# A hybrid encoder layer on eight cores: the last dense part in offset halves, with its weights over dead keys and values

## The diff under test

- Slot 3 gets an order of its own, `last_units`. All `wo` come first, with the transposes of tiles 0 and 1 among them. The queries are computed for 256 tokens at a time (`qh`): those of tiles 0 and 1, then those of tiles 2 and 3 between the scores of the first tiles. The first six units of the up-projection are computed in two halves of 256 tokens (`uph` for the first, `up` for the second).
- In slot 3 ScalarE makes the 16-bit copies of the normed tiles, in place of VectorE.
- Slot 3 has two output buffers (`OTL`) in memory attention, the second over keys that are no longer used.
- After three weights of slot 3, its weights go through seven further slots over the dead keys and values (`WSX`), from the end of attention on and once the first norm's gain and bias are loaded.
- Some semaphore names are shared; this orders nothing anew.

```diff
+    WSX = [VS[:, 8 * j:8 * j + 8, :] for j in range(4)] + [KT[:, j, :].rearrange("p (a b) -> p a b", a=8) for j in range(1, 4)]
+    OTL = [OT, KT[:, 0, 0:1024].rearrange("p (a b) -> p a b", a=8)]
...
+    W_LAST0 = min(WI[k] for k in WI if k[0] == 3)
+    W_SLOT = [i % 3 if i < W_LAST0 else (i % 3 if i < W_LAST0 + 3 else 3 + (i - W_LAST0 - 3) % 7) for i in range(len(WL))]
+    W_PREV = [max((j for j in range(i) if W_SLOT[j] == W_SLOT[i]), default=None) for i in range(len(WL))]
...
+    UP_HALF = [(ch, wh) for ch in range(3) for wh in ("a", "g")]
+
+    def last_units():
+
+        def wo(k):
+            return [("wo", k, 0)] + ([("t1", k - 2)] if k > 1 else []) + ([("ln1b", k - 1)] if k else []) + [("wo", k, 1), ("ln1", k)]
+
+        def q(h, lo, hi):
+            return [("qh", f, h) for f in range(lo, hi)]
+
+        def both(kind, li):
+            return [(kind, li, 0), (kind, li, 1)]
+
+        out = wo(0) + wo(1) + wo(2) + wo(3) + q(0, 0, 4) + [("t1", 2), ("ln1b", 3)] + q(0, 4, 8) + [("t1", 3)]
+        out += q(1, 0, 2) + both("ms", 0) + q(1, 2, 4) + both("ms", 1) + both("sm", 0) + q(1, 4, 7) + [("pt", 0)] + both("sm", 1) + q(1, 7, 8)
+        out += both("mo", 0) + [("pt", 1)] + both("ms", 2) + [("om", 0, 0)] + both("mo", 1) + both("sm", 2) + [("om", 0, 1)] + both("ms", 3)
+        out += [("pt", 2), ("ln2", 0), ("om", 1, 0)] + both("mo", 2) + both("sm", 3) + [("ln2b", 0), ("om", 1, 1), ("pt", 3), ("ln2", 1), ("om", 2, 0)]
+        out += both("mo", 3) + [("ln2b", 1), ("t2", 0), ("om", 2, 1), ("ln2", 2), ("om", 3, 0), ("ln2b", 2), ("t2", 1), ("om", 3, 1), ("ln2", 3)]
+        out += [("uph",) + u for u in UP_HALF[0:4]] + [("t2", 2), ("ln2b", 3)] + [("uph",) + u for u in UP_HALF[4:6]] + [("t2", 3)]
+        rest = [u for _, u in dense_units(3)]
+        return out + rest[rest.index(("up", 0, "a")):]
...
-    PLAN += [("d", 3) + u for _, u in dense_units(3)]
+    PLAN += [("d", 3) + u for u in last_units()]
...
+            elif kind == "qh":
+                h = a[1]
+                if li == 0:
+                    for t in (2 * h, 2 * h + 1):
+                        pe.wait_ge(*done("l1T", s, t))
+                feature_rows(("qm", s, li, h), (s, "w_q", li // 4), li % 4, 256 * h, 256)
...
+            elif kind == "uph":
+                ch, wh = a
...
+                b = claim(ring_, "u", s, wh, ch)
+                pe.wait_ge(*w_ready(s, wh, ch // 4))
+                for kc in range(8):
+                    pe.matmul(PS[:, b, 0:256], wslot(s, wh, ch // 4)[:, kc, ch % 4 * 128:(ch % 4 + 1) * 128], XT[:, kc, 0:256], start=kc == 0, stop=kc == 7)
...
+        j = W_PREV[i]
+        if j is None:
+            return [full("o", 3, 3), after("lnb", 3, 0)] if W_SLOT[i] >= 3 else []
+        waits = [full(*w_last.get(j, ("none",)))]
...
+            elif kind in ("ln1b", "ln2b") and s == 3:
...
+                act.activation(out=XB[xb_slot[job]][:, :], in_=X[:, li, :], func=AF.Identity).then_inc(*mark("xba", *job))
...
-                if pos and not misc and order[pos - 1] != 4:
-                    act.wait_ge(*full("w_om", s, order[pos - 1], 1))
-                dst = OTM if misc else OT
+                back = 2 if s == 3 else 1
+                if pos >= back and not misc and order[pos - back] != 4:
+                    act.wait_ge(*full("w_om", s, order[pos - back], 1))
+                dst = OTM if misc else OTL[li % 2 if s == 3 else 0]
```

More of the change, by code:

```diff
@@ L59, in after @@
     def after(self, *key):
-        if self.final:
-            assert key in self.final, key
-        name, v = self.final.get(key, (str(key[0]), 1))
+        if not self.final:
+            return None, 1
+        name, v = self.final[key]
         return self.sem(name), v
@@ L310, in build_program @@
     w_last = {}
+    W_LAST0 = min(WI[k] for k in WI if k[0] == 3)
+    W_SLOT = [i % 3 if i < W_LAST0 else (i % 3 if i < W_LAST0 + 3 else 3 + (i - W_LAST0 - 3) % 7) for i in range(len(WL))]
+    W_PREV = [max((j for j in range(i) if W_SLOT[j] == W_SLOT[i]), default=None) for i in range(len(WL))]
     W_SLOT0 = len([1 for w in WL if w[0][0] == 0])
     def wslot(*key):
-        w, ncols = WS[WI[key] % 3], WL[WI[key]][4]
+        w, ncols = (WS + WSX)[W_SLOT[WI[key]]], WL[WI[key]][4]
         if ncols == 512:
@@ L320, in w_ready @@
         i = WI[key]
-        return after("%s%d" % (("w" if key[0] == 0 else "ws") if WL[i][5] else "wc", i % 3), i)
+        return after("%s%d" % (("w" if key[0] == 0 else "ws") if WL[i][5] else "wc", W_SLOT[i]), i)
     def tiles_of(s):
@@ L630, in mixed_second @@
                 tokens_by("d", WIN[cb], lambda kc: XMT[:, kc, :], (nm,), NM)
-            pe.wait_ge(*after("mkbf"))
+            pe.wait_ge(*after("kbf", "m"))
             b = claim("d", "mkT")
             transposes(b, KBM, 4, NM).then_inc(*full_mark("mkT"))
-            pe.wait_ge(*after("mqbf"))
+            pe.wait_ge(*after("qbf", "m"))
             b = claim("d", "mqT")
@@ L889, in dense @@
         def dense(s, kind, *a):
+            a = tuple(a)
             ring_ = "d3" if s == 3 else "d"
@@ L935, in dense @@
                 job = ({"t1": "l1T", "t2": "l2T"}[kind], s, li)
-                pe.wait_ge(*after("xbn", *job))
+                pe.wait_ge(*after("xba" if s == 3 else "xbn", *job))
                 b = claim(ring_, *job)
@@ L950, in dense @@
                 for f in range(8):
-                    pe.wait_ge(*done("qmm" if misc else "qm", s, f))
+                    pe.wait_ge(*(done("qm", s, f, li // 2) if s == 3 else done("qmm" if misc else "qm", s, f)))
                 pe.wait_ge(*after("mkt"))
@@ L987, in dense @@
                     pe.wait_ge(*done("mo", s, li, half))
-                src = OTM if misc else OT
+                src = OTM if misc else OTL[li % 2 if s == 3 else 0]
                 token_rows(("w_om", s) + a, lambda kc: src[:, kc, 0:rows], (s, "w_om", a[1]), rows)
@@ L1000, in dense @@
                 ins.then_inc(*full_mark("um", wh, pg))
+            elif kind == "uph":
+                ch, wh = a
+                if (ch, wh) == UP_HALF[0]:
+                    for t in range(2):
+                        pe.wait_ge(*done("l2T", s, t))
+                b = claim(ring_, "u", s, wh, ch)
+                pe.wait_ge(*w_ready(s, wh, ch // 4))
+                for kc in range(8):
+                    pe.matmul(PS[:, b, 0:256], wslot(s, wh, ch // 4)[:, kc, ch % 4 * 128:(ch % 4 + 1) * 128], XT[:, kc, 0:256], start=kc == 0, stop=kc == 7)
+            elif kind == "up" and s == 3 and a in UP_HALF:
+                ch, wh = a
+                if (ch, wh) == UP_HALF[0]:
+                    for t in range(2, 4):
+                        pe.wait_ge(*done("l2T", s, t))
+                b = bank("u", s, wh, ch)
+                for kc in range(8):
+                    ins = pe.matmul(PS[:, b, 256:512], wslot(s, wh, ch // 4)[:, kc, ch % 4 * 128:(ch % 4 + 1) * 128], XT[:, kc, 256:512],
+                                    start=kc == 0, stop=kc == 7)
+                ins.then_inc(*full_mark("u", s, wh, ch))
+                w_last[WI[s, wh, ch // 4]] = ("u", s, wh, ch)
             elif kind == "up":
@@ L1034, in w_free @@
     def w_free(i):
-        waits = [full(*w_last.get(i - 3, ("none",)))] if i >= 3 else []
-        if 3 <= i < W_SLOT0 + 3 and WL[i - 3][5]:
-            waits.append(after("wb%d" % ((i - 3) % 3), i - 3))
+        j = W_PREV[i]
+        if j is None:
+            return [full("o", 3, 3), after("lnb", 3, 0)] if W_SLOT[i] >= 3 else []
+        waits = [full(*w_last.get(j, ("none",)))]
+        if j < W_SLOT0 and WL[j][5]:
+            waits.append(after("wb%d" % (j % 3), j))
         return waits
@@ L1207, in mixed_root @@
             act.wait_ge(*after("rom"))
-            squares(T3, NM, 0, "mss")
-            ret_rstd(NM, 0, "mro")
+            squares(T3, NM, 0, "ss", "m")
+            ret_rstd(NM, 0, "mro", "m")
         def mixed_trans():
@@ L1330, in dense @@
                 norm({"ln1": 0, "ln2": 2, "ln3": 4}[kind], 64 if kind == "ln3" and misc else rows)
+            elif kind in ("ln1b", "ln2b") and s == 3:
+                idx = {"ln1b": 0, "ln2b": 2}[kind]
+                job = (("l1T", "l2T")[idx // 2], s, li)
+                act.wait_ge(*full(*xb_prev[job]))
+                act.wait_ge(*after("normed", s, idx, li))
+                act.activation(out=XB[xb_slot[job]][:, :], in_=X[:, li, :], func=AF.Identity).then_inc(*mark("xba", *job))
             elif kind in ("t1", "t2"):
@@ L1335, in dense @@
                 copy(QMT[:, li, 0:512], PS[:, bank("qm", s, li), :], "qm", s, li)
+            elif kind == "qh":
+                h = a[1]
+                copy(QMT[:, li, 256 * h:256 * h + 256], PS[:, bank("qm", s, li, h), 0:256], "qm", s, li, h)
             elif kind == "qm":
@@ L1563, in mixed_second @@
         def mixed_second():
-            rope(("mrk",), ("mk",), KBM, "mkbf", NM)
-            rope(("mrq",), ("mq",), QB[0], "mqbf", NM)
+            rope(("mrk",), ("mk",), KBM, "kbf", NM, "m")
```

(11 more changed lines are left out.)

## The computation

```python
    mix = jnp.concatenate([ro, so], axis=-1) @ w_o
    x = layer_norm(DN_ALPHA * x + mix, ln1_g, ln1_b)
    x = layer_norm(DN_ALPHA * x + memory_attention(x, mem_k, mem_v, w_q_mem, w_o_mem), ln2_g, ln2_b)
    f, conv_state = conv_ffn(x, conv_past, w_up, conv_w, conv_b, w_down)
    x = layer_norm(DN_ALPHA * x + f, ln3_g, ln3_b)
...
def memory_attention(x, mem_k, mem_v, w_q, w_o):
    q = split_heads(x @ w_q, MEM_HEADS)
    s = jnp.einsum('bhtd,bhmd->bhtm', q, mem_k.astype(q.dtype)).astype(jnp.float32) * (MEM_DH ** -0.5)
    p = jax.nn.softmax(s, axis=-1).astype(x.dtype)
    o = jnp.einsum('bhtm,bhmd->bhtd', p, mem_v.astype(x.dtype))
    return merge_heads(o) @ w_o
...
def conv_ffn(x, conv_past, w_up, conv_w, conv_b, w_down):
    t = x.shape[1]
    u = x @ w_up
    ...
    a, g = jnp.split(c, 2, axis=-1)
    return (jax.nn.silu(a) * g) @ w_down, u_pad[:, -(CONV_W - 1):]
```

## Baseline

| | |
|---|---|
| time, median of 3 runs | 2234.05 us (2232.2 to 2243.47) |
| profiled execution: its time / span of its slowest core | 2235.94 us / 2234.0 us |
| spans of the eight cores | 2219.0 to 2234.0 us |
| busy: TensorE (PE) | 1776.1 us, 80% |
| busy: VectorE (DVE) | 1317.5 us, 59% |
| busy: ScalarE (ACT) | 1432.1 us, 64% |
| mean granted TensorE clock, slowest core | 0.911 |

### One profiled run, no edit

One profiled execution on the slowest core, in us unless ns is written; L12 is line 12 of the kernel. 1 busy time (PEld: TensorE's weight loads), 2 busy tenths in 40 slices (PEclk: granted clock), 3 DMA queues, 4 the chain that ended last, 5 costly groups with the idle time before them and its releaser, 6 DMA issues.

```text
span 2234.0 us, 38633 instructions; the slowest of 8 cores (2219.0 to 2234.0 us)
## 1 busy us (share of the span) xinstructions
PE 1776.1 (80%) x10491; PEld 821.7 (37%) x10676; DVE 1317.5 (59%) x2719; ACT 1432.1 (64%) x2314; POOL 223.3 (10%) x244
## 2 busy tenths in 40 slices
PE   6899587788876777789877878987787888857795
PEld 3455244444432343434333333333233333323342
DVE  2233367567663635776667367565645757474787
ACT  2222343366767686788866978997697989823562
POOL 1000010000000000121210002110000212010231
PEclk9999787899987898999989999999998999978997
DMA  9797674223144352645554112222411221241332
GB/s 169 148 177 180 130 129 85 48 54 72 35 81 133 78 113 64 152 113 136 130 139 160 47 57 79 76 76 78 168 38 58 76 76 57 70 170 54 132 127 92
DMA packets 60397, 226.59 MB, mean 101 GB/s; under 512 B 6992, under 2 KB 24992, under 8 KB 43936
## 3 DMA queue, kind: packets, MB, share of 16 engines
q0 software_dynamic: 20720, 100.00, 23.1%
q1 hardware_dynamic: 35120, 122.01, 15.6%
q10 hardware_dynamic: 4352, 2.10, 0.4%
HBM read 240.57 MB, written 51.25 MB: 131 GB/s over the span
## 4 chain that ended last, share of the span: by engine, by line
PE 42%; DVE 20%; ACT 15%; issue 14%; DMA 7%; DVEq 1%; ACTq 1%; POOL 0%; POOLq 0%; another core or an unknown queue 0%; SPq 0%
PE PS L541 7%; PE PS L906 7%; PE PS L1017 5%; ACT ARENA L1221 4%; PE PS L865 3%; PE PS L898 3%; ACT ARENA L1217 3%; PE PS L869 3%; PE PS L552 2%; PE PS L848 2%; PE PS L884 2%; DMA ARENA<-w_up 2%; DVE ARENA L1870 1%; DVE ARENA L1865 1%; ACT ARENA L1407 1%
## 5 line engine op out<-in xcount | busy, mean ns | idle before, releaser
L906 PE MATMUL PS<-ARENA 128*128 128x512 bf16 (+1 forms) x1684 | 396.4, 386 | 31.3 <-ACT ARENA L1091 10.0
L1217 ACT ACTIVATE ARENA<-PS 128x1024 f32<-128x1024 f32 (+4 forms) x333 | 299.6, 900 | 146.7 <-PE PS L852 67.2
L1315 ACT ACTIVATE ARENA<-PS 128x1024 bf16<-128x1024 f32 (+3 forms) x320 | 287.3, 898 | 74.3 <-PE PS L869 66.9
L1221 ACT ACTIVATE ARENA<-ARENA 128x1024 bf16<-128x1024 f32 (+4 forms) x333 | 310.4, 932 | 1.5
L541 PE MATMUL PS<-ARENA 128*128 128x512 bf16 (+1 forms) x1047 | 266.4, 405 | 18.2 <-DVE ARENA L1444 6.8
L1730 DVE TENSOR_TENSOR ARENA<-ARENA 128x1024 bf16<-128x1024 bf16 (+3 forms) x288 | 177.7, 617 | 143.2 <-ACT ARENA L1221 104.9
L906 PEld LDWEIGHTS PS<-ARENA 128*128 128x128 bf16 x1728 | 168.4, 101 | 238.8 <-issue 65.0
L1017 PE MATMUL PS<-ARENA 128*128 128x512 bf16 (+1 forms) x724 | 181.6, 395 | 26.7 <-DVE ARENA L1884 25.3
L865 PE MATMUL PS<-ARENA,C 128*128 128x512 bf16 (+3 forms) x613 | 175.8, 367 | 17.8 <-ACT ARENA L1221 13.8
L2037 POOL TENSOR_TENSOR ARENA<-ARENA 128x512 f32<-128x512 f32 x88 | 139.0, 1580 | 487.5 <-DVE ARENA L1873 487.4
L1091 ACT ACTIVATE ARENA<-PS 128x512 bf16<-128x512 f32 (+5 forms) x175 | 124.9, 738 | 87.6 <-PE PS L534 63.6
(11 more groups left out here) (198 smaller groups left out, 2189.2 us busy)
## 6 DMA issues: line engine op xcount, KB each, us to landing
ARENA<-w_up SPq DMA_DIRECT2D x30, 1024.0 KB, 4.9
ARENA<-xu POOLq DMA_DIRECT2D x16, 1024.0 KB, 12.3
ARENA<-lnp POOLq DMA_DIRECT2D x24, 512.0 KB, 6.2
ARENA<-w_dn SPq DMA_DIRECT2D x12, 1024.0 KB, 5.2
ARENA<-w_up POOLq DMA_DIRECT2D x10, 1024.0 KB, 10.7
w_up<-ARENA SPq DMA_DIRECT2D x10, 1024.0 KB, 6.8
ARENA<-xo POOLq DMA_DIRECT2D x16, 512.0 KB, 7.0
y_o<-ARENA POOLq DMA_DIRECT2D x16, 512.0 KB, 3.1
```

The source lines that it names most:

```text
L906: ins = pe.matmul(PS[:, b, 0:n], wslot(*wkey)[:, kc, fc * 128:(fc + 1) * 128], XT[:, kc, c0:c0 + n], start=kc == 0, stop=kc == 7)
L1217: act.activation(out=EXPZ_of(z, rows), in_=z, func=AF.Exp, scale=0.125).then_inc(*mark("expz", *key))
L1221: act.activation(out=sp, in_=EXPZ_of(z, rows), func=AF.Ln, bias=1.0, scale=1.0).then_inc(*mark("sp", *key))
L1315: act.activation(out=ATT[it["x"]][:, :, it["q0"]:512], in_=z_of(it), func=AF.Exp, scale=0.125).then_inc(*read_mark("z", *it["job"]))
```

## Forecast, written ahead of the run

TensorE was taken to run in short pieces between waits for layer norms and softmax in the fourth slot's dense part. 19 - 8 + 15 + 5 = 31 us, less 1, gave 2204 us, between 2190 and 2217.

## Timing with the edit

Run time went down by 1.3%.

The changed kernel takes 2209.6 us (median of four runs; three of them took 2206.09 to 2209.96), 0.9874 of the time before (95% interval 0.9829 to 0.9919): about 28 us less by this ratio of means, 24.8 us less by the medians of the runs that it compares (2234.05 and 2209.24 us). The forecast was 2204 us, between 2190 and 2217. In the profiled executions the slowest core's span went from 2234.0 to 2207.7 us. In some runs the cores on one half of the chip are slower at a lower clock; ratios leave such runs out, and the experiment with the full-width up-projection, where only one run of six (2211.34 us) was free of this, is read on the four undisturbed cores of its profile and without a ratio.

What follows compares the result with a forecast made beforehand.

Steps and rivals of the forecast that it cites:

- Scores 19 us earlier: Fourth slot's dense part: queries starting once tiles 0 and 1 are ready put first scores at about 2008 us, 19 earlier.
- 8 us back for the second half of the queries: Memory stage of the fourth slot: the second half of the queries, about half of 15.47 us, falls there and costs 8.
- 15 us from a second output buffer and half-width up-projections: Memory stage: both take most of three buffer holes of 3 to 4 us and 8 us before the up-projection.
- 5 us for weights fetched earlier: Feed-forward: weights fetched earlier remove a wait for w_up, 4.72 us on the chain, counted as 5 us.
- The 1 us taken off for the weight loads of the half-width products: Fourth slot's dense part: extra weight loads of the half-width products cost 1 us of the gain.
- A gain before the feed-forward is carried to the end: Feed-forward: nothing is won inside it, VectorE busy 18.59 of 20 us and TensorE 19.89; earlier gains reach the end.
- The other side: Fourth slot: late gain and bias, VectorE's queue moving holes, split products adding 5 us: 2239 us; within 0.5% 0.06, slower 0.02.

## Looking back

### Why the time came out within the forecast, and which terms were wrong

The change gains about 28 us because the order of the last dense part, with its half-width query products, lets TensorE go on while the norms and the softmax of other tiles run. With the new order alone, the weights, the buffer and the copies as before, the kernel takes 0.9853 of its time before (0.9821 to 0.9885), with all of the change 0.9874 (0.9829 to 0.9919); with the old order and all the rest it takes 0.9987 (0.9964 to 1.0010). The gain lies between the first transpose of the last slot and VectorE's first convolution step, 77.5 instead of 103.5 us, in which TensorE of the slowest core stood idle for 14.5 instead of 36.1 us; taken from the slot's first output projection it is 95.6 instead of 123.2 us. The forecast was a gain of 30 us (2204 us), made of 19, minus 8, plus 15, plus 5, less 1. The time fell within its range partly by luck: one term of 5 us was nothing, and two others were wrong in opposite directions.

**Scores 19 us earlier: right.** It was forecast that queries for two tiles at a time would start before all four are normed, and bring the first scores to about 2008 us. They came at 2008.28 us; the stretch from the slot's first output projection to them went from 59.3 to 40.3 us, 19.0 less, and that from the first transpose from 40.1 to 22.3 us. With the queries at full width the latter was 36.9 us. (The forecast put all four output projections of the slot ahead of the transposes; those of the first two tiles in fact stay among them.) That the last transpose comes earlier because VectorE no longer makes the 16-bit copies was of little use: with VectorE's copies the new order took 77.2 us up to the convolution, with ScalarE's 77.5.

**8 us back for the second half of the queries: wrong.** The forecast counted TensorE's work as time, half of 15.47 us of query products. The stretch from the scores to the up-projection took 42.9 us without these products in it and 42.5 us with them. TensorE was waiting for softmax, norms and copies there, and the products filled the waits. So the query halves are worth 15.3 us in all, 77.5 against 92.8 us from the first transpose to the convolution, where the forecast had 11 (19 less 8) for this step.

**15 us from a second output buffer and half-width up-projections: right direction, wrong cause, too large.** The holes in TensorE's work ahead of the output projections of memory attention were put down to its single output buffer. With two buffers and the old order they were still 4.14, 3.70 and 3.23 us, the same to the hundredth. What made them was ScalarE's order: the root of one tile's norm, which waits for statistics, stood before the copies that the next projection needs. With that step alone moved behind the copies, in the old order, they fell to 1.56, 1.39 and 0.65 us, and the stretch up to the convolution from 102.7 to 91.2 us. The new order too puts the next tile's copies ahead of the root, and the timeline of the changed kernel's slowest core shows no wait ahead of any of these projections. The Trainium skill, "Perfetto Trace Analysis", section "Tensor Engine Instruction (MATMUL, LD_WEIGHTS)", says that the execution queues of ScalarE and VectorE are strictly first in, first out, while TensorE's can reorder a little; the trace agrees for ScalarE, which stood 8.26 us at the root and began the copies only after it, 2.7 us after the first of them could have begun. The half-width up-projections brought TensorE to the up-projection 42.5 instead of 49.3 us after the scores, but VectorE needs both halves: its first step came 55.3 us after the scores with them and 53.6 us without. From the scores to the convolution the change won 8.2 us (63.5 to 55.3), where the forecast netted 7, by two errors that cancel: minus 8 for queries that cost nothing, and 15 where 8.2 was to be had.

**5 us for weights fetched earlier: wrong, it is nothing.** The load of w_up stood on the chain that ended last with 4.72 us, and the forecast took it for time to be won. With three weight slots in the changed kernel TensorE waited 6.2 us for w_up again, and the core that did so took 143.0 us from the convolution to the end; with seven more slots it waited 9.1 us for VectorE instead, and took 144.2 us. In the old order it was the same: 144.1 us with waits of 4.9 us for w_up, 144.2 us with seven more slots and no such wait. In the feed-forward VectorE has a path as long as TensorE's (18.59 of 20 us busy), so a wait on one of them is slack. The same forecast had said that nothing is won in the feed-forward, and then counted this in it. Without this term it would have been 25 us, against 28 by the ratio and 27.6 by the stretches. The 1 us taken off for the weight loads of the half-width products was priced by no run by itself.

**A gain before the feed-forward is carried to the end: right.** From the first convolution step to the end, the feed-forward and the last norm, it was 143.5 to 144.2 us, as a median over cores, in each of the eight kernels, whatever came before.

**The other side did not come about.** Early weight loads that delay the gain and bias, and an order that VectorE's queue can't follow, were to make 2239 us. With the extra slots or without them the stretch from the first transpose to the scores is 22.3 us, and from the slot's first output projection to the scores it is 40.3 and 39.9 us. Only the half-width up-projections cost something, 1.7 us where the forecast's other side had 5 for the split products.

### What to carry to other kernels

Read the order of work in each in-order queue, and not only the data a wait names: here one small operation that waits, placed before copies that others need, cost 11.5 us in three tiles, and a second buffer did nothing against it. A wait on the chain that ended last is worth its length only if no other engine has a path as long beside it; measure the stretch up to the next common instant before counting it. Halving a product helps where the consumer takes the halves, as the scores do tile by tile; where the consumer needs both, the first half can stand in the way of what comes next, here for about 1.7 us.

### What the runs showed of the hardware that was not expected

After 4.66 us of waiting, eight of TensorE's half-width products of the up-projection took 1.87 to 1.92 us, and 1.03 us once it had been at work again: the clock granted was 0.50 (1.2 GHz) in the first stretch and 0.97 on average in the second (columns: window, us, PE, PEld, DVE, ACT, POOL busy, PEclk, DMA share, GB/s):

```profile
2050.50:2054.00 3.50, 3.46 (x17) 2.50 (x18) 2.57 (x2) 0.50 (x2) 0.15 (x1) 0.50 0.00 0
2055.50:2063.50 8.00, 6.13 (x61) 5.16 (x60) 0.02 (x1) 3.80 (x5) 0.00 (x0) 0.97 0.33 124
```

The Trainium skill, "TensorE: Matmul & The Clock Gate", section "What's actually happening", says that the low clock is the state after idleness and that activity lifts it; the trace agrees, with 0.50 after the 4.66 us and 0.97 later. So a hole can cost more than its length: the output projections of memory attention took 5.93 and 5.30 us behind holes of 4.14 to 3.23 us, and 3.61 us behind holes of 1.56 us and less.

Nor was it expected that the feed-forward's length would stand this still. Over kernels with waits of 0 and 6.2 us for weights and with first products at either clock, the medians lie within 0.7 us, while the first transpose of the last dense part comes at times that differ by 25 us between the cores of one execution (1960.8 to 1985.8 us in the changed kernel).
